# GpSimd without drains ahead of its indirect DMAs, and a pair's y copied before the next pair's gate and up chunks

## The chip, the cores and the metric

The kernel runs on one core of one Trainium2 chip. The metric is the device time of one execution in microseconds (us). The kernel before has a median of 1395.1 us in three runs (1392.5 to 1397.02 us).

## The reference

One inference step of a decoder with two trunk layers, over 592 tokens (16 meta tokens and 512 prompt tokens, and 8 samples of 8 tokens), each a row of 1024 float32 values. Each layer is a token mixer (a gated short convolution in the first, a Conformer convolution module in the second), a layer norm, a mixture of experts, and a layer norm:

```python
h = layer_norm(ALPHA * h + mixer(h))
gp, gidx = top_k(softmax(x @ rg_w + rg_b), 1)          # 1 of 4 groups
ew, eidx = top_k(softmax(sel), 2)                      # 2 of the group's 8 experts
hid = silu(x @ w_gate[e]) * (x @ w_up[e])              # 1024 -> 256, per expert
out = sum over the 2 chosen experts of gate[e] * (hid @ w_down[e])   # 256 -> 1024
h = layer_norm(ALPHA * h + out)
```

There are 32 experts in a layer, each with 3 MiB of weights (gate, up, down). All arithmetic is in float32.

## The kernel before

**Routing and tiles.** Each token goes to 2 experts, so a layer has 1184 (token, expert) rows. They are sorted by expert into tiles of 64 rows, and two tiles make a pair (the code's "duo"): 128 partitions, of which the two halves may belong to two experts. How many pairs a layer has depends on the data. The profiled execution has 17 pairs in the first layer and 19 in the second.

**Weights.** SP loads one expert after the other into a ring of four slots (load_expert, line 419), in order, as slots come free. A slot is free when DVE has copied its gate and up weights into w_gu (copy_gu, lines 1371 and 1372, four chunks, each of two copies, one for each half of the pair) and ACT its down weights into w_dn (lines 577 and 578).

**One pair s.** The order on each engine is written out by hand, and every hand-over is a semaphore:

- GpSimd (experts, lines 797 to 829) loads the pair's 128 rows of x with an indirect DMA (load_x, line 811), and scatters the pair's 128 rows of y with another (store_y, line 817). The offsets of one pair are a column of a table; at_column copies that column into a small tile called now (line 805) and then calls drain (line 806) before the DMA is issued. The loop issues load_x(s+2) once x of pair s+1 has been transposed, and then store_y(s) once y of pair s has been copied.
- TensorE runs gate_up(s) (line 985, 32 matmuls in four chunks, each chunk waiting for its chunk of w_gu), turn_x(s+1) (line 971, which needs the x rows of pair s+1), turn_hid(s) (line 1009) and down(s) (line 1000, 16 matmuls into two banks of PSUM). Then comes gate_up(s+1).
- ACT does silu (line 588), the copies of x out of PSUM (line 568) and the down weights.
- DVE does the product of silu and up (multiply, line 1384), copies the transposed hidden rows (copy_hidT, line 1388), then copy_gu(s+1), then copy_y(s) (line 1378: y out of PSUM into y_rows). copy_gu is given the two experts' ranks, which record (line 364) reads from a table into registers of the engine's sequencer. copy_y waits for down(s) and for the y rows of the pair before to have been stored. x_rows, y_rows, w_gu and w_dn exist once each.

The DVE loop before, lines 1396 to 1400:

```python
with dve.Fori(1, last) as s:
    multiply(s, False)
    copy_hidT(s)
    copy_gu(s + 1, record(mybir.EngineType.DVE, s + 1), False)
    copy_y(s, False)
```

Of the kernel before, what the change touches and what calls it, by code (L numbers as in the profile page):

```python
# [5 lines left out]
ALU = mybir.AluOpType  # L6
# [8 lines left out]
P = 128  # L15
# [5 lines left out]
def build_decoder_step(nc, x_prompt, x_sample, state_a, state_b, meta, sc_w_in, sc_conv_w, sc_w_out,  # L21
# [48 lines left out]
    with ExitStack() as ctx:  # L70
        def sb(name, shape, dt=F32):
            return ctx.enter_context(nc.sbuf_tensor(name, shape, dt))

        def sem(name):
            return ctx.enter_context(nc.semaphore(name))
# [71 lines left out]
        blank = sb("blank", [P, 1])  # L147
# [4 lines left out]
        yidx = sb("yidx", [P, NDUO], U32)  # L152
        xidx = sb("xidx", [P, NDUO], U32)
        now = sb("now", [P, 2], U32)
        bn = sb("bn", [P, NT, 2, 6])
        mv = sb("mv", [P, NT, 2])
        sd = sb("sd", [P, NT, 2])
# [34 lines left out]
        x_rows, xT_e, y_rows = [arena[:, at + i * D:at + (i + 1) * D] for i in range(3)]  # L192
# [24 lines left out]
        x_dram = nc.dram_tensor("x_rows_dram", (T, D), F32).ap()  # L217
        y_dram = nc.dram_tensor("y_rows_dram", (PAIRS, D), F32).ap()
# [59 lines left out]
        L = range(DEPTH)  # L278
# [9 lines left out]
        dn_ready, dn_used = [[sem(f"{n}{l}") for l in L] for n in ("dn_ready", "dn_used")]  # L288
        y_copied = [sem(f"y_copied{l}") for l in L]
        y_stored = [sem(f"y_stored{l}") for l in L]  # L290
        y_fetched = [sem(f"y_fetched{t}") for t in range(NT)]
        combined = sem("combined")
        out_stored = sem("out_stored")
# [58 lines left out]
        def gu_chunk(rank, c):  # L352
            return ring_gu[:, bass.ds(rank % SLOTS, 1), 0:2, c, :].rearrange("p s u (i f) -> p s u i f", i=2)
# [4 lines left out]
        def as_gu(ap):  # L358

            return ap.rearrange("p (o i u f) -> p o u i f", o=1, u=2, i=2)  # L360

        def record(engine, s, first=0, n=2):

            return nc.values_load_multi_w_load_instructions(tab[0:1, bass.ds(2 * s + (T_RECORD + first), n)],
                                                            engines=(engine,), min_val=0, max_val=E - 1)[1]

        def last_duo(eng):

            return eng.value_load(tab[0:1, T_LAST:T_LAST + 1], min_val=PAIRS // P - 1, max_val=NDUO - 1)
# [370 lines left out]
        def _(pool):  # L740
# [28 lines left out]
            for v in (sc_conv_w[0].rearrange("k (j c) -> (k j) c", c=P),  # L769
# [4 lines left out]
                n = v.shape[0]  # L774
# [22 lines left out]
            def experts(l):  # L797

                pool.wait_ge(tab_ready, l + 1)
                last = last_duo(pool)  # L800
                x_bound, y_bound = pool.to_reg(T - 1), pool.to_reg(PAIRS - 1)

                def at_column(i, column, s):

                    nc.gpsimd.tensor_copy(now[:, i:i + 1], column[:, bass.ds(s, 1)])
                    pool.drain()  # L806
                    return bass.IndirectOffsetOnAxis(ap=now[:, i:i + 1], axis=0)

                def load_x(s):

                    pool.indirect_dma_start(x_rows, None, x_dram[:], at_column(0, xidx, s), bounds_check=x_bound,  # L811
                                            oob_is_err=False).then_inc(x_loaded[l], 16)

                def store_y(s):

                    pool.wait_ge(y_copied[l], s + 1)
                    pool.indirect_dma_start(y_dram[:], at_column(1, yidx, s), y_rows, None, bounds_check=y_bound,
                                            oob_is_err=False).then_inc(y_stored[l], 16)

                pool.wait_ge(x_stored, 16 * NT * (l + 1))  # L820
                load_x(0)
                pool.wait_ge(x_turned[l], 1)
                load_x(1)
                with pool.Fori(0, last - 1) as s:
                    pool.wait_ge(x_turned[l], s + 2)
                    load_x(s + 2)
                    store_y(s)
                store_y(last - 1)
                store_y(last)

            for layer in L:
                if layer == 1:

                    pool.wait_ge(b2_loaded, 16)
                    for t in range(NT):
                        n = ROWS[t]
# [316 lines left out]
        def _(dve):  # L1153
# [207 lines left out]
            def experts(l):  # L1361
                dve.wait_ge(tab_ready, l + 1)
                last = last_duo(dve)

                def copy_gu(s, ranks, first):

                    dve.wait_ge(weights_ready, ranks[1] + (SEQ_EXP[l] + 1))
                    for c in range(NCH):
                        if not first:
                            dve.wait_ge(gu_used[l], NCH * s + (c - NCH + 1))  # L1370
                        nc.vector.tensor_copy(as_gu(w_gu[:, 0, c, :]), gu_chunk(ranks[0], c))  # L1371
                        nc.vector.tensor_copy(as_gu(w_gu[:, 1, c, :]), gu_chunk(ranks[1], c)).then_inc(gu_ready[l], 1)  # L1372

                def copy_y(s, first):
                    dve.wait_ge(dn_used[l], FK * s + (FK + 1))
                    if not first:
                        dve.wait_ge(y_stored[l], 16 * s)
                    nc.vector.tensor_copy(y_rows.rearrange("p (i n) -> p i n", i=2), ps[:, B_Y:B_Y + 2, :]).then_inc(y_copied[l], 1)

                def multiply(s, first):  # L1380
                    dve.wait_ge(silu_done[l], s + 1)
                    if not first:
                        dve.wait_ge(hid_turned[l], s)
                    nc.vector.tensor_tensor(hid, silu_sb, ps[:, B_GU, F:2 * F], ALU.mult).then_inc(hid_done[l], 1)  # L1384

                def copy_hidT(s):
                    dve.wait_ge(hid_turned[l], s + 1)
                    nc.vector.tensor_copy(hidT, ps[:, B_HIDT, 0:F].rearrange("p (k n) -> p k n", k=FK)).then_inc(hidT_ready[l], 1)  # L1388

                dve.sem_inc(gu_ready[l], 1)  # L1390
                copy_gu(0, record(mybir.EngineType.DVE, 0), True)
                multiply(0, True)
                copy_hidT(0)
                copy_gu(1, record(mybir.EngineType.DVE, 1), False)
                copy_y(0, True)
                with dve.Fori(1, last) as s:
                    multiply(s, False)
                    copy_hidT(s)
                    copy_gu(s + 1, record(mybir.EngineType.DVE, s + 1), False)
                    copy_y(s, False)  # L1400
                multiply(last, False)
                copy_hidT(last)
                copy_y(last, False)
# [59 lines left out]
            mixer_tail(0)  # L1463
            route(0)
            experts(0)
            combine(0)

# [60 lines left out]
            mixer_tail(1)  # L1528
            route(1)
            experts(1)  # L1530
            combine(1)

# [28 lines left out]
```

## Time and profile before

| what | value |
|---|---|
| median of 3 runs | 1395.1 us |
| the profiled execution's own time | 1391.81 us |
| its span in the profile | 1390.0 us |
| mean granted TensorE clock | 0.864 of full speed |
| PE busy | 1048.7 us, 75% of the span |
| DVE busy | 701.9 us, 50% |
| POOL busy | 275.9 us, 20% |
| pairs of tiles, layer 1 and layer 2 | 17 and 19 |

The profile shows one execution. Its span is 1.8 us shorter than that execution's own time, and that time is 3.3 us below the median of the runs. Busy times count the work of an engine, not its waits. A clock of 1.0 is 2.4 GHz and one of 0.5 is 1.2 GHz.

### The profile page before, as it was taken

The numbers are of one execution on the slowest core, as the hardware profiler recorded it, in microseconds if no ns is written. First come the engines' busy times: TensorE is split into PE (matmuls) and PEld (weight loads), VectorE is DVE, ScalarE is ACT, GpSimd is POOL, SyncE is SP. The second block draws the span as 40 slices with busy tenths as digits, with TensorE's granted clock in tenths as the row PEclk, the third lists the DMA queues.
The fourth block names the chain that finished last, engine by engine and source line by source line (L and its number), as shares of the span: only waits on it lengthen the run. The fifth ranks groups of instructions, "written<-read, shape, count | busy, mean of one in ns | idle before, by whom it ended". The sixth has DMA issues, their size and how long they took to land.

```text
span 1390.0 us, 16504 instructions
## 1 busy us (share of the span) xinstructions
PE 1048.7 (75%) x5223; PEld 650.1 (47%) x5223; DVE 701.9 (50%) x1286; ACT 323.8 (23%) x428; POOL 275.9 (20%) x327
## 2 busy tenths in 40 slices
PE   5999999938777777821969999369838778779750
PEld 4999975433223332311968997224523233333320
DVE  2323324454434443457599999743364343445338
ACT  2221210015233332312210110220023333334210
POOL 3333320001111111113336564000001111111100
PEclk8999999958899988965989999689959888899885
DMA  9141120177999999841030120000359999876923
GB/s 309 47 145 61 61 94 16 67 305 294 422 408 360 404 392 395 303 158 45 15 121 1 62 91 1 12 0 31 145 238 378 410 373 379 319 295 238 372 86 131
DMA packets 71739, 277.49 MB, mean 200 GB/s; under 512 B 14699, under 2 KB 33183, under 8 KB 45919
## 3 DMA queue, kind: packets, MB, share of 16 engines
q1 hardware_dynamic: 56248, 235.16, 43.5%
q10 hardware_dynamic: 4823, 22.09, 4.3%
q0 software_dynamic: 10624, 19.65, 4.0%
q8 instruction: 28, 0.46, 0.1%
q14 instruction: 16, 0.13, 0.0%
HBM read 268.66 MB, written 27.26 MB: 213 GB/s over the span
## 4 chain that ended last, share of the span: by engine, by line
PE 42%; DVE 23%; issue 17%; DMA 14%; POOLq 1%; ACT 1%; POOL 1%; SPq 0%; ACTq 0%; DVEq 0%; PEldq 0%
DVE ring L1508 14%; PE ps L887 13%; DMA arena<-x_rows_dram,now 12%; PE ps L907 10%; PE ps L985 7%; PE ps L1000 4%; PE ps L971 4%; PE ps L919 1%; DVE bn L1189 1%; DVE h L1199 1%; DVE h L1412 1%; DVE h L1414 1%; DMA h<-in_x_sample_dram 1%; POOLq L806 1%; PE ps L1141 1%
## 5 line engine op out<-in xcount | busy, mean ns | idle before, releaser
L985 PE MATMUL ps<-arena 128*64 128x512 f32 x1152 | 257.1, 599 | 2.2 <-ACT arena L568 2.2
L1508 DVE SCALAR_TENSOR_TENSOR ring<-arena,cvec,ring 128x528 f32<-128x528 f32 x360 | 189.2, 602 | 0.0
L1000 PE MATMUL ps<-arena 128*64 128x512 f32 x576 | 155.8, 690 | 21.3 <-DVE arena L1388 18.9
L887 PE MATMUL ps<-hT_hi,w_hi 128*128 128x296 f32 x640 | 145.1, 309 | 33.8 <-POOL w_lo L791 13.1
L985 PEld LDWEIGHTS ps<-arena 128*64 128x64 f32 x1152 | 84.3, 139 | 168.2 <-issue 158.7
L907 PE MATMUL ps<-ring 128*128 128x512 f32 (+1 forms) x320 | 141.8, 603 | 11.9 <-ACT ring L734 11.9
L791 POOL TENSOR_TENSOR w_lo<-ring,w_hi 128x512 fp32r<-128x512 f32 x80 | 108.9, 1364 | 206.0 <-ACT w_hi L542 206.0
L887 PE MATMUL ps<-hT_lo,w_hi 128*128 128x296 f32 x640 | 141.6, 303 | 0.0
L887 PE MATMUL ps<-hT_hi,w_lo 128*128 128x296 f32 x640 | 141.6, 303 | 0.0
L971 PE MATMUL ps<-ident,arena 128*128 128x128 f32 x288 | 54.8, 349 | 105.5 <-DMA arena<-x_rows_dram,now 105.5
L887 PEld LDWEIGHTS ps<-hT_hi,w_hi 128*128 128x128 f32 x640 | 105.2, 193 | 41.4 <-issue 30.6
L1371 DVE COPY arena<-ring 128x1024 f32 x144 | 99.5, 691 | 49.6 <-issue 46.9
L542 ACT CAST w_hi<-ring 128x512 fp32r<-128x512 f32 x80 | 49.4, 620 | 253.4 <-PE ps L887 144.6
L971 PEld LDWEIGHTS ps<-ident,arena 128*128 128x128 f32 x288 | 44.6, 206 | 135.1 <-DMA arena<-x_rows_dram,now 128.7
L887 PEld LDWEIGHTS ps<-hT_lo,w_hi 128*128 128x128 f32 x640 | 106.2, 193 | 0.0
L887 PEld LDWEIGHTS ps<-hT_hi,w_lo 128*128 128x128 f32 x640 | 105.9, 192 | 0.0
L577 ACT COPY arena<-ring 128x1024 f32 x72 | 75.1, 1043 | 127.2 <-PE ps L1000 91.4
L907 PEld LDWEIGHTS ps<-ring 128*128 128x128 f32 (+1 forms) x320 | 58.8, 186 | 89.5 <-issue 77.0
L1372 DVE COPY arena<-ring 128x1024 f32 x144 | 98.8, 686 | 0.0
L1000 PEld LDWEIGHTS ps<-arena 128*64 128x64 f32 x576 | 45.0, 160 | 110.5 <-issue 109.1
L1384 DVE TENSOR_TENSOR arena<-arena,ps 128x256 f32<-128x256 f32 x36 | 15.2, 421 | 155.5 <-ACT arena L588 155.5
L811 POOL DMA_INDIRECT arena<-x_rows_dram,now x36 | 39.3, 1092 | 230.8 <-issue 230.8
(205 smaller groups left out, 1042.5 us busy)
## 6 DMA issues: line engine op xcount, KB each, us to landing
ring<-in_moe_w_gate_dram SPq DMA_DIRECT2D x64, 1024.0 KB
ring<-in_moe_w_up_dram SPq DMA_DIRECT2D x64, 1024.0 KB
ring<-in_moe_w_down_dram SPq DMA_DIRECT2D x64, 1024.0 KB
ring<-in_sc_w_in_dram SPq DMA_DIRECT2D x12, 1024.0 KB
ring<-in_cf_w_pw_dram SPq DMA_DIRECT2D x4, 1536.0 KB
ring<-y_rows_dram ACTq DMA_DIRECT2D x6, 1024.0 KB, 7.0
ring<-in_sc_w_out_dram SPq DMA_DIRECT2D x2, 2048.0 KB
x_rows_dram<-h ACTq DMA_DIRECT2D x8, 512.0 KB, 2.6
```

The source lines that it names most:

```text
L542: nc.scalar.copy(w_hi[:, i % 2], raw_chunk(p, c)).then_inc(w_hi_ready, 1)
L577: nc.scalar.copy(w_dn[:, 0, k, :], down_chunk(ranks[0], k).rearrange("p s n -> p (s n)"))
L791: nc.gpsimd.tensor_tensor(w_lo[:, i % 2], raw_chunk(p, c), w_hi[:, i % 2].bitcast(F32), ALU.subtract).then_inc(w_lo_ready, 1)
L811: pool.indirect_dma_start(x_rows, None, x_dram[:], at_column(0, xidx, s), bounds_check=x_bound, oob_is_err=False).then_inc(x_loaded[l], 16)
L887: last = nc.tensor.matmul(ps[:, pair + a, 0:HALF], w[:, i % 2, kc, :], x[:, k, a * HALF:(a + 1) * HALF], start=(k == 0 and w is w_hi and x ...
L907: last = nc.tensor.matmul(ps[0:n, 2 * (t % 2) + half, :], mixT[:, j, t * P:t * P + n], w[:, j, :], start=(j == 0), stop=(j == C - 1))
L971: last = nc.tensor.transpose(ps[:, B_TURN + k // 4, (k % 4) * P:(k % 4 + 1) * P], xv[:, k, :], ident[:])
L985: ins = nc.tensor.matmul(ps[own, B_GU, :], xT_e[:, k, own], w_gu[:, x, c, i * 2 * F:(i + 1) * 2 * F], start=(k == 0), stop=(k == C - 1))
L1000: ins = nc.tensor.matmul(ps[own, B_Y + half, :], hidT[:, k, own], w_dn[:, x, k, half * DH:(half + 1) * DH], start=(k == 0), stop=(k == FK ...
L1371: nc.vector.tensor_copy(as_gu(w_gu[:, 0, c, :]), gu_chunk(ranks[0], c))
L1372: nc.vector.tensor_copy(as_gu(w_gu[:, 1, c, :]), gu_chunk(ranks[1], c)).then_inc(gu_ready[l], 1)
L1508: ins = nc.vector.scalar_tensor_tensor(out=out, in0=src, scalar=cf_tap(k, j), in1=out, op0=ALU.mult, op1=ALU.add)
```

## The change

The drain behind the copy into now goes. In its place the copy increments a semaphore (x_at or y_at), GpSimd waits for that semaphore, and a subtraction of one column from itself goes into a new tile of one column, spare, which nobody reads. On DVE, copy_y(s) moves ahead of copy_gu(s+1), in the loop and in the two lines before it.

```diff
+        spare = sb("spare", [P, 1])
...
+        x_at, y_at = [[sem(f"{n}{l}") for l in L] for n in ("x_at", "y_at")]
...
-                def at_column(i, column, s):
+                def at_column(i, column, s, copied):
-                    nc.gpsimd.tensor_copy(now[:, i:i + 1], column[:, bass.ds(s, 1)])
-                    pool.drain()
+                    nc.gpsimd.tensor_copy(now[:, i:i + 1], column[:, bass.ds(s, 1)]).then_inc(copied[l], 1)
+                    pool.wait_ge(copied[l], s + 1)
+                    nc.gpsimd.tensor_tensor(spare[:], blank[:], blank[:], ALU.subtract)
                     return bass.IndirectOffsetOnAxis(ap=now[:, i:i + 1], axis=0)
...
                 copy_hidT(0)
+                copy_y(0, True)
                 copy_gu(1, record(mybir.EngineType.DVE, 1), False)
-                copy_y(0, True)
                 with dve.Fori(1, last) as s:
                     multiply(s, False)
                     copy_hidT(s)
+                    copy_y(s, False)
                     copy_gu(s + 1, record(mybir.EngineType.DVE, s + 1), False)
-                    copy_y(s, False)
```

## Rows read from the trace of the kernel before

**Rows 1.** The page's head: span and instructions.

```profile
span 1390.0 us, 16504 instructions
```

**Rows 2.** The chain that ended last, by line, shares of the span.

```profile
DVE ring L1508 14%; PE ps L887 13%; DMA arena<-x_rows_dram,now 12%; PE ps L907 10%; PE ps L985 7%; PE ps L1000 4%; PE ps L971 4%; PE ps L919 1%; DVE bn L1189 1%; DVE h L1199 1%; DVE h L1412 1%; DVE h L1414 1%; DMA h<-in_x_sample_dram 1%; POOLq L806 1%; PE ps L1141 1%
```

**Rows 3.** Line 806 (drain): duration in ns, min/median/max, first and last start.

```profile
L806 POOLq DRAIN  x72: 321/6808/8980, 308.8 to 1343.6; - x72
```

**Rows 4.** POOL's timeline: start, duration, [idle before]; seven indirect DMAs further; the layer's last.

```profile
366.48 1.04 POOL L811 DMA_INDIRECT arena<-x_rows_dram,now  x1 [7.64 <-issue]
...
430.00 1.01 POOL L817 DMA_INDIRECT y_rows_dram<-arena,now  x1 [8.80 <-issue]
...
601.34 0.97 POOL L817 DMA_INDIRECT y_rows_dram<-arena,now  x1 [0.85 <-issue]
```

**Rows 5.** Line 811 (x loads) and, second, line 817 (y stores).

```profile
DMA to landing us min/median/max: 3.3/7.8/9.2
...
DMA to landing us min/median/max: 2.6/8.3/9.6
```

**Rows 6.** PE's timeline: gate_up of single pairs, layer 1, then layer 2.

```profile
333.21 7.04 PE L985 MATMUL ps<-arena 128*64 128x512 f32 x32
...
586.05 7.04 PE L985 MATMUL ps<-arena 128*64 128x512 f32 x32
...
1052.55 7.04 PE L985 MATMUL ps<-arena 128*64 128x512 f32 x32
...
1316.85 7.04 PE L985 MATMUL ps<-arena 128*64 128x512 f32 x32
...
1329.40 7.04 PE L985 MATMUL ps<-arena 128*64 128x512 f32 x32
```

**Rows 7.** DVE's timeline: copy_hidT, first chunk of copy_gu; last copy_y of layer 1.

```profile
479.24 0.42 DVE L1388 COPY arena<-ps 128x256 f32<-128x256 f32 x1 [0.93 <-issue]
480.85 0.69 DVE L1371 COPY arena<-ring 128x1024 f32 x1 [1.19 <-issue]
481.46 0.68 DVE L1372 COPY arena<-ring 128x1024 f32 x1
...
598.92 1.23 DVE L1378 COPY arena<-ps 128x1024 f32<-128x1024 f32 x1 [3.92 <-PE ps L1000]
```

**Rows 8.** PE's timeline: down of the same two pairs.

```profile
479.80 3.65 PE L1000 MATMUL ps<-arena 128*64 128x512 f32 x16 [0.59 <-issue]
...
595.13 3.65 PE L1000 MATMUL ps<-arena 128*64 128x512 f32 x16 [0.59 <-DVE arena L1388]
```

**Rows 9.** DVE's sequencer, line 364, in the stretch 479 to 481.

```profile
L364 DVEq TENSOR_LOAD <-tab x1: 528/528/528, 479.3 to 479.3; - x1
```

**Rows 10.** PE's timeline: turn_x after a stall of [..], then that pair's down.

```profile
356.52 1.97 PE L971 MATMUL ps<-ident,arena 128*128 128x128 f32 x8 [3.72 <-DMA arena<-x_rows_dram,now]
...
359.51 5.27 PE L1000 MATMUL ps<-arena 128*64 128x512 f32 x16 [0.59 <-DVE arena L1388]
...
374.56 1.17 PE L971 MATMUL ps<-ident,arena 128*128 128x128 f32 x8 [2.91 <-DMA arena<-x_rows_dram,now]
...
376.56 5.28 PE L1000 MATMUL ps<-arena 128*64 128x512 f32 x16 [0.59 <-issue]
...
392.49 1.16 PE L971 MATMUL ps<-ident,arena 128*128 128x128 f32 x8 [3.79 <-DMA arena<-x_rows_dram,now]
...
394.69 4.75 PE L1000 MATMUL ps<-arena 128*64 128x512 f32 x16 [0.59 <-DVE arena L1388]
...
548.22 1.17 PE L971 MATMUL ps<-ident,arena 128*128 128x128 f32 x8 [2.42 <-DMA arena<-x_rows_dram,now]
...
550.22 3.65 PE L1000 MATMUL ps<-arena 128*64 128x512 f32 x16 [0.59 <-DVE arena L1388]
```

**Rows 11.** SP's issues of expert loads: two issues, seven experts apart.

```profile
352.23 0.34 SPq L419 DMA_DIRECT2D ring<-in_moe_w_gate_dram  x1
...
410.39 0.33 SPq L419 DMA_DIRECT2D ring<-in_moe_w_gate_dram  x1
```

More of the change, by code:

```diff
@@ L801, in experts @@
                 x_bound, y_bound = pool.to_reg(T - 1), pool.to_reg(PAIRS - 1)
-                def at_column(i, column, s):
-                    nc.gpsimd.tensor_copy(now[:, i:i + 1], column[:, bass.ds(s, 1)])
-                    pool.drain()
+                def at_column(i, column, s, copied):
+                    nc.gpsimd.tensor_copy(now[:, i:i + 1], column[:, bass.ds(s, 1)]).then_inc(copied[l], 1)
+                    pool.wait_ge(copied[l], s + 1)
+                    nc.gpsimd.tensor_tensor(spare[:], blank[:], blank[:], ALU.subtract)
                     return bass.IndirectOffsetOnAxis(ap=now[:, i:i + 1], axis=0)
                 def load_x(s):
-                    pool.indirect_dma_start(x_rows, None, x_dram[:], at_column(0, xidx, s), bounds_check=x_bound,
+                    pool.indirect_dma_start(x_rows, None, x_dram[:], at_column(0, xidx, s, x_at), bounds_check=x_bound,
                                             oob_is_err=False).then_inc(x_loaded[l], 16)
@@ L816, in store_y @@
                     pool.wait_ge(y_copied[l], s + 1)
-                    pool.indirect_dma_start(y_dram[:], at_column(1, yidx, s), y_rows, None, bounds_check=y_bound,
+                    pool.indirect_dma_start(y_dram[:], at_column(1, yidx, s, y_at), y_rows, None, bounds_check=y_bound,
                                             oob_is_err=False).then_inc(y_stored[l], 16)
```

## Prediction

> **What bounds the kernel now.** I read the chain of waits first. Over the span of 1390.0 us [rows 1] the indirect load of x rows alone holds 12% of it, beside the mixers' lines, which the change does not touch [rows 2]. So the two expert stages are what to look at, and in them the wait of TensorE for x. The line of the drain shows why x is late: its 72 executions have a median of 6808 ns [rows 3]. POOL's timeline then shows a fixed alternation of x load and y store: from 366.48 to 430.00 seven indirect DMAs follow each other, 63.52 / 7 = 9.07 us apart [rows 4], while one of them takes 7.8 or 8.3 us from issue to landing [rows 5]. Each drain thus lasts until the DMA before it has landed. With a quiet queue, at the last store of the first layer, the idle time in front of the DMA is 0.85 us instead of some 8 [rows 4]. A pair needs two indirect DMAs, 18.1 us at that pace.
>
> Last, TensorE's own timeline, which gives the yardstick of the sum. The matmuls of gate_up mark one pair each. Between 333.21 and 586.05 lie 15 pairs, 252.84 / 15 = 16.86 us each; between 1052.55 and 1329.40 lie 17 pairs, 16.29 us each [rows 6]. A pair that did not wait for x takes 12.55 us (1316.85 to 1329.40 [rows 6]): PE is then never without work for long, as w_gu of the next pair is already copied when down ends.
>
> **Step 1, the drains go.** In the 32 pairs counted above this takes away the waits for x, because the x load can be issued as soon as the transpose of the pair before has freed x_rows. Its cover is then the rest of the pair: some 12 to 15 us of down and gate_up against 7.8 us (9.2 at most) of landing [rows 5] and about 1 us of copy, wait, subtraction and issue. The y store has cover too: copy_y of the next pair comes a whole period later, and the store lands in 8.3 us, 9.6 at most [rows 5]. The replacement (a semaphore wait and one subtraction of a column, per DMA) is not in this trace. Its lower bound is nothing, its upper bound the 0.85 us of a quiet drain [rows 4]; I take 0.4. In the loop that is hidden by the cover just named; without that cover it would cost 0.8 us a pair. At the ends of a stage, where the first x load and the last y store stand open, it gains 0.45 us each, four times: 2 us in all. Alone, this step would bring a pair towards 12.55 us, or to the weights' pace.
>
> **Step 2, copy_y ahead of copy_gu.** This is the step that decides. copy_y(s) waits for down(s), and copy_gu(s+1) is now queued behind it on DVE. gate_up(s+1) needs the first chunk of that copy, and it stands on PE right behind down(s). So in each pair PE idles between down and gate_up, where it had no gap. The chain is:
>
> - end of down to the start of copy_y: 595.13 + 3.65 = 598.78, and copy_y starts at 598.92: 0.14 us [rows 7, 8].
> - start of copy_y to the first copy of copy_gu. In front of copy_gu DVE's sequencer reads the two ranks. The load starts at 479.3, while copy_hidT has only just started (479.24), so it runs beside the instruction in front of it [rows 7, 9]. From the start of copy_hidT to that first copy it is 480.85 - 479.24 = 1.61 us [rows 7]. copy_y lasts 1.23 us, so 1.61 holds for it as well. Were the load to begin only after copy_y, it would be 1.23 + 1.19 = 2.42; the row speaks for 1.61.
> - the two copies of the first chunk: 0.61 + 0.68 = 1.29 us [rows 7].
> - DVE's end to PE's start: copy_hidT ends at 479.66, down starts at 479.80: 0.14 us [rows 7, 8].
>
> Together 3.2 us (4.0 with the late load). The other three chunks come every 1.2 us and gate_up uses one per 1.76 us, so they add nothing. The slots of the ring come free about a chunk later against gate_up, which is covered by the loads' own queue (see the third rival). What copy_y's earlier place gains is an earlier y store, which nothing waits for once the drains are gone.
>
> **Step 3, the clock after the gap.** A gap of 3.2 us is as long as many stalls for x, and there the clock can be read. After stalls of 2.91, 3.72 and 3.79 us the granted clock goes to 1.2 GHz for a while: the following down takes 5.28, 5.27 and 4.75 us, against 3.65 us at 2.4 GHz, and after the second turn_x too takes 1.97 in place of 1.17 us. That is 1.63, 2.42 and 1.10 us lost. After a stall of 2.42 us nothing is lost (3.65 us) [rows 10]. For the new gap, which lies above the shortest stall that cost something, I take the middle one, 1.63 us, with 0 and 2.42 as bounds. TensorE: Matmul & The Clock Gate, section "Loop structure matters more than you think", in the Trainium skill, has it otherwise: copying a result out of PSUM on DVE between two tiles does not break TensorE's warmth, and the next matmuls follow at once. By that rule this term would be nothing, and the outcome that of the first rival. Here the next matmuls do not follow at once, which is why I stay with the rows.
>
> **The sum.** A pair takes 12.55 + 3.2 + 1.63 = 17.4 us. In the first layer the second gate_up moves from 333.21 to 336.4 (one gap), and 15 pairs further the last one starts at 336.4 + 15 x 17.4 = 597.4 instead of 586.05: 11.4 us later. In the second layer it is 1055.75 + 17 x 17.4 = 1351.55 instead of 1329.40: 22.2 us later. What follows the last gate_up is as before. 33.6 less the 2 us of step 1 makes 31.6 us. On the profiled execution's own 1391.8 us that is 1423.4; the median of the runs shown lies 3.3 us above that execution, so I forecast 1427 us. The break-even pair is (249.6 + 273.7 + 2) / 32 = 16.4 us, a clock loss of 0.67 us.
>
> **The rivals.**
>
> *The clock holds* (faster). Mechanism: after the gap ahead of gate_up the granted clock stays at 2.4 GHz, as after the stall of 2.42 us. A pair then takes 15.75 us, the first layer ends 13.4 us earlier, the second 5.9, and with the 2 us that is -21.3: 1374 us. For it: PE is busy for 12 us between gaps, and one stall cost nothing. Against it: all three longer stalls of the rows cost over 1 us. It decides from a loss under 0.67 us a pair. Chance 0.13.
>
> *The weights set the pace of the first layer, with the clock held.* From 352.23 to 410.39 SP issues seven experts, 8.31 us each [rows 11], or 16.6 us for a pair with two new ones. With 15 pairs at 16.6 the first layer ends 0.6 us earlier, and the sum is 0.6 + 5.9 + 2 = 8.5 us less, 1387; mixed with some loss of clock it comes out near no change. Against it: only 28 experts are loaded in 15 pairs, 28 x 8.31 / 15 = 15.5 us each, and at 17.4 us a pair it is hidden in any case. Chance 0.09, of which 0.06 within 0.3%.
>
> *The change doesn't do what it says on GpSimd.* The new wait, or the indirect DMA itself, still holds until the DMA before has landed. Then POOL's 2 x 9.07 = 18.1 us sets the pair: 607.9 and 1363.5 for the last two gate_ups, 21.9 + 34.1 = 56 us later, 1451 us. Against it: the wait shows on the drain's own line [rows 3]. GPSIMD Engine Reference, section "2.1 Instruction dispatch", in the Trainium skill, says that an instruction's completion gates what waits on its semaphore and nothing else; by that rule the new wait ends with the small copy, and no run shown has such a pair of instructions in front of a DMA. Chance 0.08.
>
> **How the numbers follow.** The forecast has 0.70. Its bounds: a loss of 1.10 us makes 32 x 0.53 = 17 us less, 1410; a loss of 2.42, or the late load of ranks (0.8 us), 25 us more, 1452. The range of 1398 to 1452 takes these in and reaches to the cases near no change and to the third rival; it leaves out the first rival and the worst corner, some 0.2. A measurement of this kernel can tell about 0.3%, 4 us, from no change. Faster by more than that: the first rival and part of the second, 0.16. Within: 0.06. Slower: the forecast and the third rival, 0.78.
>
> **What would show it right or wrong.** In the changed kernel's trace no idle time of some 8 us is left in front of the indirect DMAs, and turn_x no longer waits for x. A gap of about 3.2 us stands between every down and gate_up, released by the first chunk's copy on line 1372, and gate_up takes over 8 us where it took 7.04. A pair takes 17.4 us. The forecast is wrong if gate_up stays at 7.04 us (the first rival), if copy_gu's first copy waits for SP (the second), or if turn_x still waits for the x DMA (the third).

## The result, and the profile after

The changed kernel takes 1437.68 us (median of four runs, 1436.27 to 1438.79), the kernel before 1395.23 us in the same comparison. The ratio is 1.0305, with a 95% interval of 1.0286 to 1.0325: 42.5 us slower. The profiled execution of the changed kernel took 1438.79 us with a span of 1437.0 us, 47 us more than the profiled execution of before.

The chain that ended last, by line, from the page of the changed kernel (its lines are up to 3 higher than before: gate_up is 988, down 1003, turn_x 974, copy_y 1381, the chunks 1374 and 1375):

```profile
PE ps L988 22%; DVE ring L1511 13%; PE ps L890 13%; PE ps L910 10%; PE ps L1003 9%; PE ps L974 3%; DVEq L366 2%; DVE arena L1375 2%; DMA ring<-in_sc_w_in_dram 1%; PE ps L922 1%; DVE arena L1391 1%; DVE bn L1192 1%; DVE h L1202 1%; DVE h L1415 1%; PE ps L1012 1%
```

The indirect load of x, 12% of the span before [rows 2], is no longer among the first. gate_up (L988) has taken its place with 22%, where it had 7%. The next lines are PE's timeline of that kernel: the first layer's second gate_up, one pair, the gate_ups of five pairs that follow each other, and the layer's last gate_up:

```profile
336.04 8.78 PE L988 MATMUL ps<-arena 128*64 128x512 f32 x32 [2.86 <-DVE arena L1375]
...
442.47 8.79 PE L988 MATMUL ps<-arena 128*64 128x512 f32 x32 [3.10 <-DVE arena L1375]
451.18 1.16 PE L974 MATMUL ps<-ident,arena 128*128 128x128 f32 x8
...
453.29 3.65 PE L1003 MATMUL ps<-arena 128*64 128x512 f32 x16 [0.59 <-DVE arena L1391]
460.05 8.66 PE L988 MATMUL ps<-arena 128*64 128x512 f32 x32 [3.10 <-DVE arena L1375]
...
477.51 8.46 PE L988 MATMUL ps<-arena 128*64 128x512 f32 x32 [3.10 <-DVE arena L1375]
...
494.78 10.06 PE L988 MATMUL ps<-arena 128*64 128x512 f32 x32 [3.12 <-DVE arena L1375]
...
513.64 8.78 PE L988 MATMUL ps<-arena 128*64 128x512 f32 x32 [3.10 <-DVE arena L1375]
...
602.38 8.78 PE L988 MATMUL ps<-arena 128*64 128x512 f32 x32 [3.10 <-DVE arena L1375]
```

turn_x (L974) follows gate_up at once, so the wait for x is gone. Between down and gate_up stands an idle time of 3.10 us, released by the second copy of the first chunk (L1375), and gate_up takes 8.5 to 10.1 us where it took 7.04 [rows 6]. Its lengths repeat every five pairs (8.79, 8.66, 8.46, 10.06, 8.78). From 336.04 to 602.38 lie 15 pairs, 17.76 us each, against 16.86 before.

That it is the clock is seen in the granted clock, read in short windows of the same profile. In the gate_up at 442.47 it is 0.50 from 444 to 446 us and 1.00 from 447 us on; in the long one at 494.78 it is 0.50 up to 500 us and 1.00 from 501 us on. In the down between two of them (453.29 to 456.94) it is 1.00.

In the second layer, these are the first and the last gate_up of the changed kernel:

```profile
1056.35 9.17 PE L988 MATMUL ps<-arena 128*64 128x512 f32 x32 [1.10 <-ACT arena L570]
...
1375.22 8.46 PE L988 MATMUL ps<-arena 128*64 128x512 f32 x32 [3.10 <-DVE arena L1375]
```

and from the kernel before the first gate_up of that layer, and the down ahead of its last gate_up (1329.40 [rows 6]):

```profile
1038.02 9.08 PE L985 MATMUL ps<-arena 128*64 128x512 f32 x32 [1.10 <-ACT arena L568]
...
1325.92 3.65 PE L1000 MATMUL ps<-arena 128*64 128x512 f32 x16 [0.59 <-DVE arena L1388]
```

On DVE, the same pair at 457 us:

```profile
457.08 1.22 DVE L1381 COPY arena<-ps 128x1024 f32<-128x1024 f32 x1 [3.92 <-PE ps L1003]
458.70 0.69 DVE L1374 COPY arena<-ring 128x1024 f32 x1 [0.39 <-issue]
459.31 0.69 DVE L1375 COPY arena<-ring 128x1024 f32 x1
```

copy_y starts 0.14 us after down has ended (453.29 + 3.65), the first copy 1.62 us after copy_y's start, the second one ends 1.3 us later: the chain of step 2, each part as read from [rows 7, 8].

On POOL, the two indirect DMAs of that pair, with the copy, the subtraction and the idle time in front of each:

```profile
452.51 0.18 POOL L807 COPY now<-xidx 128x1 uint32 x1 [9.17 <-PE ps L974]
452.78 0.19 POOL L809 TENSOR_TENSOR spare<-blank 128x1 f32<-128x1 f32 x1
453.27 1.03 POOL L814 DMA_INDIRECT arena<-x_rows_dram,now  x1 [0.31 <-issue]
458.47 0.18 POOL L807 COPY now<-yidx 128x1 uint32 x1 [4.17 <-DVE arena L1381]
458.73 0.71 POOL L809 TENSOR_TENSOR spare<-blank 128x1 f32<-128x1 f32 x1
459.60 1.31 POOL L820 DMA_INDIRECT y_rows_dram<-arena,now  x1 [0.15 <-issue]
```

Instead of 7 to 9 us [rows 3, 4] there are 0.3 and 0.15 us ahead of the DMA. GpSimd now waits for PE (9.17 us, for turn_x) and DVE (4.17 us, for copy_y), and inside the loop nobody waits for it. The drains did what they seemed to do, and taking them away gave nothing here; experiment 2 shows that with the new order they held nothing up.

### The profile page after: what moved, and what is told of

It reads as the page before. It is cut to its first block, busy times and chain, and to the rows that moved or that the text cites. A ratio compares the mean times of both kernels' runs of the same rounds, so it can differ in the third digit from the quotient of the medians.

```text
span 1437.0 us, 16536 instructions
## 1 busy us (share of the span) xinstructions
PE 1083.4 (75%) x5223; PEld 646.5 (45%) x5223; DVE 709.1 (49%) x1286; ACT 323.7 (23%) x428; POOL 313.6 (22%) x399
## 4 chain that ended last, share of the span: by engine, by line
PE 62%; DVE 25%; issue 4%; DVEq 3%; DMA 3%; ACT 1%; POOL 0%; ACTq 0%; POOLq 0%; SPq 0%; PEldq 0%
PE ps L988 22%; DVE ring L1511 13%; PE ps L890 13%; PE ps L910 10%; PE ps L1003 9%; PE ps L974 3%; DVEq L366 2%; DVE arena L1375 2%; DMA ring<-in_sc_w_in_dram 1%; PE ps L922 1%; DVE arena L1391 1%; DVE bn L1192 1%; DVE h L1202 1%; DVE h L1415 1%; PE ps L1012 1%
## 5 line engine op out<-in xcount | busy, mean ns | idle before, releaser
L988 PE MATMUL ps<-arena 128*64 128x512 f32 x1152 | 322.0, 722 | 107.5 <-DVE arena L1375 105.3
L988 PEld LDWEIGHTS ps<-arena 128*64 128x64 f32 x1152 | 94.6, 165 | 333.9 <-issue 179.1
L1003 PE MATMUL ps<-arena 128*64 128x512 f32 x576 | 131.5, 598 | 21.2 <-DVE arena L1391 21.2
L807 POOL COPY now<-xidx 128x1 uint32 (+1 forms) x36 | 6.4, 179 | 606.3 <-PE ps L974 311.0
L1381 DVE COPY arena<-ps 128x1024 f32<-128x1024 f32 x36 | 44.1, 1224 | 140.9 <-PE ps L1003 140.9
L1374 DVE COPY arena<-ring 128x1024 f32 x144 | 98.8, 686 | 17.8 <-issue 16.2
L1375 DVE COPY arena<-ring 128x1024 f32 x144 | 104.7, 727 | 0.0
L590 ACT ACTIVATE arena<-ps 128x256 f32<-128x256 f32 x36 | 13.8, 384 | 343.0 <-PE ps L988 343.0
L1003 PEld LDWEIGHTS ps<-arena 128*64 128x64 f32 x576 | 39.3, 136 | 88.6 <-issue 87.2
## 6 DMA issues: line engine op xcount, KB each, us to landing
ring<-in_sc_w_in_dram SPq DMA_DIRECT2D x12, 1024.0 KB, 12.1
```

Source lines behind the costliest of these rows:

```text
L988: ins = nc.tensor.matmul(ps[own, B_GU, :], xT_e[:, k, own], w_gu[:, x, c, i * 2 * F:(i + 1) * 2 * F], start=(k == 0), stop=(k == C - 1))
L1003: ins = nc.tensor.matmul(ps[own, B_Y + half, :], hidT[:, k, own], w_dn[:, x, k, half * DH:(half + 1) * DH], start=(k == 0), stop=(k == FK ...
```

## The experiments

All experiments were made from the changed kernel or the kernel before, and compute all of the reference. Each was timed in three rounds against the kernel before; ratios are to it, with a 95% interval. The kernel before had a median of 1396.2 us beside experiments 1, 2, 4 and the first run of 3, and of 1393.1 us beside the others.

**1. Only the drains go.** From the changed kernel, with DVE's order put back:

```diff
-                    copy_y(s, False)
                     copy_gu(s + 1, record(mybir.EngineType.DVE, s + 1), False)
+                    copy_y(s, False)
```

and the same for the first pair.

> Only the drains go; DVE copies the gate and up chunks ahead of y, as before the change. Theory (the order on DVE is what costs, the missing drains gain): no gap between down and gate_up, gate_up at 7.04 us, no wait for x; a pair that has its weights takes 12.55 us, and the pace of the weights, 8.31 us an expert, sets the rest: the first layer's last gate_up some 20 us earlier than before, the second layer's some 45 us, 1325 to 1345 us in all. Rival (the x load is hidden or late anyway, the drains were no bound): within 10 us of the kernel before, 1385 to 1405 us. Rival (the new wait and subtraction on GpSimd cost what the change lost): slower than before, 1410 us or more.

Measured: 1347.6 us, a ratio of 0.969 (0.963 to 0.975), 48.6 us faster than before. That is the theory, 3 us past the upper end of what was expected. Three gate_ups of it on PE's timeline, then DVE's waits for weights and SP's for their DMAs (us in total, times, longest):

```profile
330.78 7.04 PE L988 MATMUL ps<-arena 128*64 128x512 f32 x32
...
343.33 7.04 PE L988 MATMUL ps<-arena 128*64 128x512 f32 x32
...
425.81 9.19 PE L988 MATMUL ps<-arena 128*64 128x512 f32 x32 [5.23 <-DVE arena L1375]
```

```profile
DVE arena L1374 <- SPq L487: 102.2, 20, 7.7
...
SPq L487 <- DMA ring<-in_moe_w_down_dram: 206.4, 46, 6.5
```

The pair that begins at 330.78 takes 12.55 us, with gate_up at 7.04 and no gap. From about 345 us on the gap in front of gate_up is back in most pairs, up to 5.2 us, but what stands behind it now is SP: the first copy waits 20 times, 102.2 us in all, for SP to pass on that the weights have come, and SP in turn for their DMAs. So without drains the weights are the bound in these pairs, and the waits for them also cost clock (9.19 us at 425.81, where the granted clock is 0.77). From 345 to 545 us, in the first layer, the DMA engines are busy for 1.00 of the time and move 406 GB/s; before the change it was 0.99 and 398 GB/s. The first layer thus had little to give: its last gate_up comes 16.7 us earlier than before, that of the second layer 45.8 us earlier.

**2. Only the order changes.** The kernel before, its drains kept, with copy_y(s) ahead of copy_gu(s + 1).

> Only DVE's order changes, the drains stay. Theory: a pair needs two indirect DMAs behind drains, 2 x 9.07 = 18.1 us, and PE has the gap and the slower clock on top of what it had, so it is slower than the changed kernel: a pair takes 18.1 us, 1445 to 1460 us. Rival (the order alone makes up the loss and the drains are then hidden): as the changed kernel, 1433 to 1442 us. Rival (the loss comes from GpSimd): as the kernel before, 1390 to 1400 us.

Measured: 1438.27 us, 1.033 (1.027 to 1.039). The first rival holds, my expectation of 18.1 us a pair does not. The drain's own line, POOL's timeline and one pair on PE:

```profile
L806 POOLq DRAIN  x72: 321/332/4221, 308.7 to 1389.2; - x72
```

```profile
397.86 1.03 POOL L811 DMA_INDIRECT arena<-x_rows_dram,now  x1 [0.84 <-issue]
402.79 0.18 POOL L805 COPY now<-yidx 128x1 uint32 x1 [3.90 <-DVE arena L1378]
406.58 1.07 POOL L817 DMA_INDIRECT y_rows_dram<-arena,now  x1 [3.61 <-issue]
```

```profile
423.25 8.79 PE L985 MATMUL ps<-arena 128*64 128x512 f32 x32 [3.12 <-DVE arena L1372]
...
434.07 3.65 PE L1000 MATMUL ps<-arena 128*64 128x512 f32 x16 [0.59 <-DVE arena L1388]
440.84 8.78 PE L985 MATMUL ps<-arena 128*64 128x512 f32 x32 [3.11 <-DVE arena L1372]
```

The median drain is 332 ns instead of 6808 [rows 3]: only the drain ahead of a y store still waits, here 3.61 us for the x load issued some 5 us before the copy, and by the time the next x load is due the store has landed (4.6 us from issue to landing in the median of this run, 8.3 before [rows 5]). The loss of 42 us is therefore that of the order alone, with drains or without.

**3. TensorE kept busy in the gap.** The changed kernel with matmuls behind each down but a layer's last, into a bank of PSUM that the stage does not use:

```diff
+                def fill():
+                    for i in range(FILL):
+                        nc.tensor.matmul(ps[:, 4, :], ident[:], rw[:].rearrange("p l c w -> p (l c w)")[:, 0:BANK], start=True, stop=True)
...
                     down(s, False)
+                    fill()
```

With FILL = 6:

> The changed kernel with six matmuls of 128x512 behind each down, into a bank of PSUM that nobody reads, so that TensorE works through most of the gap (some 2.6 of 3.1 us). Theory (the gap costs twice, by itself and by the clock after it): gate_up back at 7.04 us with the gap still there, a pair takes 12.55 + 3.2 = 15.8 us in place of 17.8, 60 to 65 us less than the changed kernel: 1370 to 1380 us. Rival (gate_up is slow because its chunks come late from DVE, not by the clock): gate_up stays above 8 us and the time within 5 us of the changed kernel, 1433 to 1443 us.

Measured: 1448.22 us, 1.040 (1.033 to 1.046), outside both expectations. PE's timeline tells why:

```profile
437.87 3.65 PE L1004 MATMUL ps<-arena 128*64 128x512 f32 x16 [0.60 <-DVE arena L1398]
441.45 5.42 PE L1011 MATMUL ps<-rw,ident 128*128 128x512 f32 x12
446.80 7.09 PE L989 MATMUL ps<-arena 128*64 128x512 f32 x32
```

The six matmuls take 5.42 us and not 2.6, so they are longer than the gap and delay gate_up. gate_up is back at 7.09 us, but as it starts later here, its chunks are further ahead of it too, so this run does not yet tell the clock from chunks that come late. With FILL = 3:

> As the kernel with six matmuls behind each down, but with three: the six took 5.42 us, longer than the gap, so three take 2.7 us and fit into it. Theory (the clock is 1.9 us of each pair's loss): gate_up at 7.09 us, a pair takes 15.8 us, 62 us less than the changed kernel and 4 more at the ends of the stages, 1368 to 1380 us. Rival (gate_up's slowness moves elsewhere, or the weights' pace comes through at 16.6 us a pair): 1385 us or more.

Measured: 1384.34 us, 0.994 (0.992 to 0.996): 53.3 us less than the changed kernel's median (51 us by the two ratios, as the two were not timed together). Two gate_ups that follow each other on its timeline, and the wait for weights:

```profile
430.17 7.09 PE L989 MATMUL ps<-arena 128*64 128x512 f32 x32 [0.33 <-DVE arena L1382]
...
442.88 2.84 PE L1011 MATMUL ps<-rw,ident 128*128 128x512 f32 x6
446.06 7.09 PE L989 MATMUL ps<-arena 128*64 128x512 f32 x32 [0.33 <-DVE arena L1382]
```

```profile
DVE arena L1381 <- SPq L488: 12.1, 8, 2.8
```

Now the matmuls fit into the gap, 0.33 us is left of it, gate_up takes 7.09 us, and a pair 15.89 us (430.17 to 446.06), as the theory has it. The first chunk still releases gate_up, as in the changed kernel, and the granted clock in the gate_up at 446.06 is 1.00 throughout. Nothing but PE's work in the gap has changed, so 17.76 - 15.89 = 1.9 us of each pair's loss is the clock. The time lies 4 us above what the theory gave and just below what the rival gave, as a part of the rival is true as well: 8 pairs wait for the weights, 12.1 us in all, and the 15 pairs of the first layer take 16.3 us on average. In the changed kernel, at 17.8 us a pair, these waits came to 1.6 us.

**4. The ranks first.** The changed kernel with the two ranks read ahead of copy_y:

```diff
+                    ranks = record(mybir.EngineType.DVE, s + 1)
                     copy_y(s, False)
-                    copy_gu(s + 1, record(mybir.EngineType.DVE, s + 1), False)
+                    copy_gu(s + 1, ranks, False)
```

> The changed kernel, with the two ranks read into registers ahead of copy_y, not behind it. Theory: the first copy of the chunks starts when copy_y ends, 0.4 us sooner, so the gap is 2.7 us in place of 3.1; 34 gaps make 13 us less, 1420 to 1428 us, and more if the shorter gap costs the clock less often. Rival (the ranks' load is hidden, or the wait for the weights sets the start): no difference, 1435 to 1440 us.

Measured: 1416.07 us, 1.016 (1.010 to 1.022), 21.6 us less than the changed kernel and 4 us below the expected range. DVE, and the same pairs on PE:

```profile
400.22 1.23 DVE L1381 COPY arena<-ps 128x1024 f32<-128x1024 f32 x1 [3.92 <-PE ps L1003]
401.36 0.68 DVE L1374 COPY arena<-ring 128x1024 f32 x1
```

```profile
430.62 3.65 PE L1003 MATMUL ps<-arena 128*64 128x512 f32 x16 [0.59 <-DVE arena L1391]
436.89 8.78 PE L988 MATMUL ps<-arena 128*64 128x512 f32 x32 [2.62 <-DVE arena L1375]
...
453.98 8.78 PE L988 MATMUL ps<-arena 128*64 128x512 f32 x32 [2.62 <-DVE arena L1375]
```

The first copy follows copy_y without an idle time, and the gap is 2.62 us. It is 0.48 us shorter, which makes 16 us over 34 gaps; most of the rest comes from gate_up, which now stays at 8.78 us, where its mean in the first layer was 8.95 and every fifth one took 10.06.

**5. y between the chunks.** From the changed kernel: two chunks, then y, then two chunks; copy_gu is given the chunks to copy, and the first pair is changed likewise.

```diff
+                    ranks = record(mybir.EngineType.DVE, s + 1)
+                    copy_gu(s + 1, ranks, False, range(0, NCH // 2))
                     copy_y(s, False)
-                    copy_gu(s + 1, record(mybir.EngineType.DVE, s + 1), False)
+                    copy_gu(s + 1, ranks, False, range(NCH // 2, NCH))
```

> No drains, and DVE copies two of the four chunks of the next pair, then y, then the other two chunks; the ranks are read ahead of all of them. Theory (what costs is only that the first chunk stands behind down): y is out of PSUM as early as in the changed kernel, but no gap stands between down and gate_up, so the time is that of the kernel without drains and with the old order, 1340 to 1355 us. Rival (the early y store itself costs, by its collision with the x load or the weights): 1365 us or more.

Measured: 1348.75 us, 0.970 (0.966 to 0.973), the same as experiment 1. In both the weights are the bound (here the first copy waits for them 21 times, 103.9 us in all), so a small gain or loss could be hidden. As far as these times show, an early y costs nothing in itself and gains nothing either; what counts is what stands in front of the first chunk.

**6. The same order with drains.**

> The order of e5_split with the drains kept. Theory (in the kernel with the new order alone the drains were hidden because the pair had grown to 17.8 us): with the pair short again the drains come back as the bound, turn_x waits for x, and the time is near that of the kernel before, 1380 to 1400 us. Rival (the early y store is what hides the drains, whatever the pair's length): as without drains, 1340 to 1355 us.

Measured: 1393.29 us, 1.002 (0.999 to 1.005). The theory holds. PE's timeline of two pairs:

```profile
405.32 1.97 PE L971 MATMUL ps<-ident,arena 128*128 128x128 f32 x8 [2.81 <-DMA arena<-x_rows_dram,now]
...
408.31 5.30 PE L1000 MATMUL ps<-arena 128*64 128x512 f32 x16 [0.59 <-DVE arena L1389]
...
423.46 1.16 PE L971 MATMUL ps<-ident,arena 128*128 128x128 f32 x8 [2.99 <-DMA arena<-x_rows_dram,now]
...
425.45 5.26 PE L1000 MATMUL ps<-arena 128*64 128x512 f32 x16 [0.59 <-DVE arena L1389]
```

turn_x waits for x again, 2.81 and 2.99 us, and the clock drops after it: the granted clock is 0.50 in the turn_x at 405.32 and 0.68 in either down. So in experiment 2 it was the longer pair that hid the drains, not the early store.

## Why the prediction was right

It forecast 1427 us in a range of 1398 to 1452, and slower at 0.78; 1437.7 was measured, by the mechanism it had put first. By its steps:

- **Step 1** (the drains): its cover holds. No DMA waits for the one before, and turn_x waits for x only at the head of a stage. What it said of this step alone, "towards 12.55 us, or to the weights' pace", is experiment 1: 12.55 us while the weights are there, then their pace. The replacement was taken at 0.4 us a DMA, with 0.85 as upper bound; the copy's wait, subtraction and idle time come to 0.6 us for an x load (452.69 to 453.27) and to 0.95, above that bound, for a y store (458.65 to 459.60). Both are hidden. The 2 us that were to be gained at the ends of the stages do not show: from the last gate_up of the first layer to the first of the second, and from the last of the second to the end, the changed kernel takes 3.2 us longer in all, as much as the two slow last gate_ups alone.
- **Step 2** (the gap): 3.2 us was summed, 3.10 to 3.18 measured behind all but the first pair of a layer (2.86 and 2.87). The choice of 1.61 us for the ranks was right (1.62), and experiment 4 shows that 0.48 us of it can be saved (400.22 to 401.36). One thing was overlooked: the 12.55 us of a pair without a gap hold an overlap of 0.17 us, as gate_up starts at 1329.40 and down, by the profile, ends at 1325.92 + 3.65 = 1329.57. The gap takes that away too, so it costs 3.3 us.
- **Step 3** (the clock) is the term that was mis-sized. 1.63 us was taken, the middle of three stalls; the 15 gate_ups of the first layer lose 1.91 on average (their mean is 8.95 us), and the runs with matmuls in the gap show the same 1.9. Over 32 pairs that is 9 us. "What follows the last gate_up is as before" was wrong as well: the last gate_up of each layer is slow too, by 1.7 and 1.4 us.
- **The sum**: the last gate_up of the first layer was to start 11.4 us later, and starts 16.3 later (602.38 against 586.05); the second layer was to lose 22.2 us and loses 27.5 (45.8 us later in all, of which 18.3 come from the layer before). With the last term that makes the 47 us between the two profiled executions, where 31.6 had been summed: the sum is 15 us short, within its range. Between the medians it is 42.5, and the forecast of 1427 only 11 us short. That it looks better there is luck: the profiled execution of the kernel before lies 3.4 us below the median, that of the changed kernel 1.1 above.
- **The first rival** (the clock holds) fell: all gate_ups behind the gap are slow. The rule that copying a result out of PSUM on DVE leaves TensorE warm (TensorE: Matmul & The Clock Gate, "Loop structure matters more than you think", in the Trainium skill) is stated for next matmuls that follow at once. The traces do not contradict it: in experiment 1, with the copy behind the chunks, gate_up follows at once and takes 7.04 us (330.78). Here the copy stood ahead of the chunks, the next matmuls came 3.1 us later, and took 1.9 us more.
- **The second rival** (the weights) did not decide, but is there: it is the bound of experiment 1, and shows in 8 pairs of experiment 3's second run.
- **The third rival** (the drain's wait stays in another form) fell in the trace. Its price was wrong as well. It took 18.1 us a pair from a timeline in which each DMA was issued as soon as the one before had landed; with the new order and the drains kept a pair takes 17.6 us (423.25 to 440.84 is one) and the drains are hidden: the two landings there, 8.1 and 4.6 us in the median, leave room in it. Why the y store lands sooner there was not tested.

## What to carry to other kernels

Ask of every moved instruction what stands behind it on its engine, and whether the engine that waits for that has other work: a copy of 1.2 us moved by one place left a gap of 3.1 us in every pair here, and cost 1.9 us more through the clock. Two edits that are each read as a gain or a loss need not add up: the drains were worth 49 us with the old order and nothing with the new one, because the longer pair hid them. So time each part of a change alone before it is dropped as a whole; half of this one, the drains' removal, gives a kernel that is 3% faster than the one before and 6% faster than the changed one (1347.6 against 1437.7 us).

## What was not expected of the hardware

A drain on GpSimd lasted until the indirect DMA before it had landed, 6.8 us in the median of the kernel before [rows 3], and 0.32 to 0.33 us where that had been done (the shorter half of the drains in experiment 2). The prediction had read that; the small cost of what took its place is new. The semaphore wait and the small subtraction in its place took 0.4 to 1.0 us, all 72 times.

The length of gate_up behind a constant gap was not constant: 8.46 to 10.06 us in a cycle of five pairs, and 8.78 us throughout where the gap was 2.62 instead of 3.10 us. Why the cycle has five steps was not tested.

Nor does the length of the gap alone say whether the clock falls. The first line is from experiment 5, the second from experiment 1:

```profile
409.73 7.19 PE L988 MATMUL ps<-arena 128*64 128x512 f32 x32 [3.64 <-DVE arena L1376]
...
358.05 8.78 PE L988 MATMUL ps<-arena 128*64 128x512 f32 x32 [1.99 <-DVE arena L1375]
```

Behind 3.64 us of idle time gate_up took 7.19 us with a granted clock of 1.00, behind 1.99 us it took 8.78 us at 0.80. What decides it in these runs stays open; so step 3's reading, that a gap costs because it is longer than the shortest stall that cost something, holds for the constant gap of this kernel and is no rule.
